# Combining expert outputs tile by tile: a selection of ones and zeros in float32r products, gates applied to the copies

## The chip, the cores and the metric

The kernel runs on one core of one Trainium2 chip. Its time is the device time of one launch in microseconds (us); of several runs the median is taken. Times inside the kernel come from one profiled execution.

## What is computed

The reference is one inference step of a two-layer backbone on two streams of 128 tokens each (256 tokens in all, width 1024). Each layer has a mixer part (attention, convolution, linear attention), which the change does not touch, and then a mixture of experts, which it does:

```python
def hier_moe(h, p):
    gp = jax.nn.softmax((h @ p['moe_wg'] + p['moe_bg']).astype(jnp.float32), axis=-1)
    gw, gi = lax.top_k(gp, 1)                       # one of 4 groups for each token
    el = (h @ p['moe_we'] + p['moe_be']).astype(jnp.float32).reshape(lead + (N_GROUPS, EXPERTS_PER_GROUP))
    el = jnp.take_along_axis(el, gi[..., None], axis=-2)[..., 0, :]
    ev, ei = lax.top_k(jax.nn.softmax(el, axis=-1), TOP_K)   # two of its 8 experts
    ev = ev / jnp.sum(ev, axis=-1, keepdims=True)
    ...
    hid = jax.nn.silu(jnp.einsum('bnd,edf->bnef', h, p['moe_w1'])) * jnp.einsum('bnd,edf->bnef', h, p['moe_w3'])
    return jnp.einsum('bnef,efd->bnd', hid * gate.astype(h.dtype)[..., None], p['moe_w2'])
```

There are 32 experts with 256 hidden units each. Each has three weight matrices of 1 MB (float32), so a layer reads 96 MB of expert weights. All data is float32.

## The kernel before

Only tokens that chose an expert are given to it. They are placed in tiles of 32 slots (CAP): 32 main tiles, one for each expert, and 15 spill tiles for experts with more than 32 tokens, 47 tiles (NT) in each layer, in a fixed order (ORDER): main tiles 0 to 4, then after each odd expert a spill tile. A spill tile's weights come by indirect DMA from GpSimd's queue, which leaves out the rows of a spill that nobody needs; the main experts' weights come from SP's queue. Four sets of weight buffers are used in turn (tile_set). A set is loaded again when PE has read it for the tile four places earlier.

In the loop over tiles i, PE issues in this order:

- up(i), line L1392: 16 products with 32 columns of stationary tokens and 256 moving columns of W1 or W3, in the four column groups of the array, into bank 4.
- spread(q), L1464 and L1467, in every fourth tile and the last: for the four tiles (a quad) it writes, on 32 rows for each tile, which slot each token has in the tile's expert, and each token's gate, into bank 7.
- down(i-1), L1423: 8 products with 32 stationary hidden columns. The outputs of a tile lie in bank 5 as four row blocks of 32 rows: block c has the output features 256c to 256c+255 of the 32 slots.
- turned(i), L1403: the two transposing products that bring up's result to features on rows, into bank 6.
- combine(q, r), L1435, from the sixth tile on: one fourth of the finished quad's combination into the output. Two products of 128 rows (4 tiles of 32 slots) by 128 columns (output features) by 256 tokens are added into bank r. Banks 0 to 3 hold the layer's whole output, features on rows.
- gathered(chunk, piece), L1364, in 20 of the 47 tiles (PIECE_AT): 8 float32r products that collect the tokens of later tiles into bank 7.

A float32 product shows as two instructions of each kind in the records, a float32r product as one. A float32 value is carried in float32r products as two parts, hi and lo.

ACT copies up's result (part, L938), applies SiLU (L942), copies two of the four row blocks of down's result into yS (L931, evacuate_high) and half of the gathered pieces (L953). DVE computes hid (L1920), copies the other two row blocks (L1912, evacuate_low), turns spread's result into the combination's matrix sT (combine_weights: L1894 an equality with the slot number, L1895 a multiplication by the gate), and copies the other gathered pieces (L1928). yS has a quad's 4 x 32 slots on its 128 rows and all 1024 features on its columns. In tile 0 DVE also does spill_tokens, spill_owners and spill_rows (L1844 to L1873), and in tile 1 spill_sets. After the loop come the gated residual (DVE, L1547), whose eight steps each wait for one of four increments of y_psum, and the next norm.

down(i) waits for the copies of tile i-1 (ys_ready, ya_ready), since bank 5 is the only one.

## Time and profile before

| what | value |
|---|---|
| median of 3 runs (lowest to highest) | 956.78 us (955.28 to 957.67) |
| the profiled execution's own time | 959.38 us |
| its span, first to last instruction | 957.6 us |
| mean granted TensorE clock | 0.944 of full speed |
| PE busy | 854.1 us, 89% of the span |
| DVE / ACT / POOL busy | 427.6 / 331.9 / 155.8 us |
| DMA read | 290.99 MB, mean 304 GB/s |
| chain that ended last | PE 64%, DVE 15%, DMA 12%, ACT 6% |

The loop over the tiles runs from 240.9 to about 497 us in layer 0 and from 705.0 to 940.7 us in layer 1. "Busy" for PE counts pipelined products, so it does not say that the array does useful work all that time; what counts below is the distance from one tile's first product to the next one's.

### The profile page before, as it was taken

The page shows a single profiled execution, that of the slowest core. Times are in us where ns is not written, and L with a number is a line of the kernel's source. Part 1 is how long each engine was busy: PE and PEld are TensorE (multiplying, and loading weights), DVE is VectorE, ACT ScalarE, POOL GpSimd, SP SyncE. Part 2 cuts the span into 40 slices and gives each one's busy share as a digit, 9 for nine tenths or more (in the row PEclk, how much of TensorE's full clock was granted, in tenths as well). Part 3 has the DMA queues.
Part 4 walks back from the last instruction along what each step waited for, and adds up shares of the span by engine and source line. Part 5 has one row for each costly group of instructions (what it writes and reads, how often), then busy time and mean ns, then how long its engine had stood idle before and what let it go on. Part 6 is the DMA issues. An engine that isn't in the chain of part 4 may idle for free.

```text
span 957.6 us, 20715 instructions
## 1 busy us (share of the span) xinstructions
PE 854.1 (89%) x8891; PEld 596.6 (62%) x8893; DVE 427.6 (45%) x930; ACT 331.9 (35%) x746; POOL 155.8 (16%) x168
## 2 busy tenths in 40 slices
PE   5599988996976999999997998979689999999996
PEld 3289636875544566665564984658566666665554
DVE  1357978434521233322345699861643323232225
ACT  2356415332321223232335751351422333223233
POOL 5000010000341222223400002000002222232410
PEclk9799979995998899999997998999789999999998
DMA  9954954874799999999991476563649999999961
GB/s 363 341 178 141 394 220 168 330 300 182 311 387 415 419 416 412 416 413 410 382 305 42 137 256 271 177 236 124 263 157 416 403 414 413 413 417 410 402 256 44
DMA packets 97974, 290.99 MB, mean 304 GB/s; under 512 B 24874, under 2 KB 50172, under 8 KB 80988
## 3 DMA queue, kind: packets, MB, share of 16 engines
q1 hardware_dynamic: 76566, 278.31, 74.4%
q0 software_dynamic: 18784, 9.81, 3.6%
q10 hardware_dynamic: 2534, 1.56, 0.5%
q8 instruction: 71, 1.16, 0.5%
q14 instruction: 19, 0.16, 0.0%
HBM read 376.19 MB, written 1.47 MB: 394 GB/s over the span
## 4 chain that ended last, share of the span: by engine, by line
PE 64%; DVE 15%; DMA 12%; ACT 6%; issue 2%; SPq 1%; ACTq 0%; DVEq 0%
PE bank L1392 15%; DMA ring<-in_moe_w 9%; PE bank L1423 8%; PE bank L1435 7%; PE bank L1058 6%; PE bank L1292 5%; PE bank L1364 5%; PE bank L1403 5%; DVE acc L1691 4%; DMA ada<-in_ada_w 3%; PE bank L1001 2%; PE bank L1464 1%; ACT hT L727 1%; DMA ring<-in_w_in 1%; PE bank L1201 1%
## 5 line engine op out<-in xcount | busy, mean ns | idle before, releaser
L1920 DVE TENSOR_TENSOR hid<-bank,act 128x64 f32<-128x64 f32 x94 | 21.1, 225 | 262.7 <-ACT act L942 262.7
L1435 PE MATMUL bank<-sT,hT 128*128 128x256 f32 (+1 forms) x384 | 102.4, 394 | 0.0
L1392 PE MATMUL bank<-later,hg 128*32 128x256 f32 x1536 | 94.4, 387 | 8.8 <-DMA later<-in_moe_w 8.5
L938 ACT ACTIVATE part<-bank 128x256 f32<-128x256 f32 x94 | 36.1, 384 | 189.1 <-PE bank L1392 189.1
L1392 PE MATMUL bank<-ring,hg 128*32 128x256 f32 x1472 | 89.4, 383 | 11.6 <-DMA ring<-in_moe_w 9.3
L696 POOL DMA_INDIRECT ring<-in_moe_w,row_up x28 | 28.3, 1012 | 323.3 <-DVE row_down L1873 249.1
L1912 DVE COPY hT<-bank 32x256 f32<-32x256 f32 x188 | 78.0, 415 | 5.8 <-PE bank L1423 2.5
L1403 PEld LDWEIGHTS bank<-cst,part 128*128 128x128 f32 x376 | 49.4, 191 | 40.2 <-ACT part L938 29.1
L1392 PEld LDWEIGHTS bank<-later,hg 128*32 128x32 f32 x1536 | 45.4, 111 | 45.8 <-issue 9.8
L931 ACT ACTIVATE hT<-bank 32x256 f32<-32x256 f32 x188 | 70.9, 377 | 6.6 <-PE bank L1423 3.1
L1392 PEld LDWEIGHTS bank<-ring,hg 128*32 128x32 f32 x1472 | 43.7, 109 | 46.4 <-DMA ring<-in_moe_w 10.9
L1435 PEld LDWEIGHTS bank<-sT,hT 128*128 128x128 f32 (+1 forms) x384 | 66.9, 192 | 6.4 <-issue 0.8
L942 ACT ACTIVATE act<-bank 128x64 f32<-128x64 f32 x94 | 21.1, 224 | 133.1 <-PE bank L1403 133.1
L1403 PE MATMUL bank<-cst,part 128*128 128x64 f32 x376 | 62.3, 289 | 1.0 <-ACT part L938 1.0
L1691 DVE SCALAR_TENSOR_TENSOR acc<-zp,convT,acc 128x256 f32<-128x256 f32 x120 | 61.8, 556 | 1.9
L1364 PE MATMUL bank<-Sr,tok_hi 128*128 128x256 f32 x192 | 58.6, 335 | 2.8 <-DVE Sr L1838 2.8
L1292 PE MATMUL bank<-mixT,ring 128*128 128x256 f32 x256 | 56.9, 381 | 2.9 <-DVE mixT L1761 1.8
L1058 PE MATMUL bank<-x_hi,win_hi 128*128 128x256 f32 x192 | 55.4, 289 | 1.8 <-DVE win_lo L1587 1.8
L1292 PEld LDWEIGHTS bank<-mixT,ring 128*128 128x128 f32 x256 | 48.1, 190 | 10.5 <-DVE mixT L1761 2.6
L1058 PE MATMUL bank<-x_lo,win_hi 128*128 128x256 f32 x192 | 54.3, 283 | 0.0
L1058 PE MATMUL bank<-x_hi,win_lo 128*128 128x256 f32 x192 | 54.3, 283 | 0.0
L1423 PE MATMUL bank<-later,hid 128*32 128x256 f32 x768 | 50.4, 379 | 2.2 <-DVE hT L1912 2.2
(353 smaller groups left out, 1492.4 us busy)
## 6 DMA issues: line engine op xcount, KB each, us to landing
later<-in_moe_w SPq DMA_DIRECT2D x96, 1024.0 KB, 11.3
ring<-in_moe_w SPq DMA_DIRECT2D x96, 1024.0 KB, 11.4
ring<-in_ada_w SPq DMA_DIRECT2D x40, 1024.0 KB, 8.4
ring<-in_w_in SPq DMA_DIRECT2D x14, 1024.0 KB, 9.0
ada<-in_ada_w SPq DMA_DIRECT2D x8, 1024.0 KB, 20.1
ring<-in_w_out SPq DMA_DIRECT2D x8, 1024.0 KB, 8.7
wuq<-in_mla_wuq POOLq DMA_DIRECT2D x2, 768.0 KB, 12.3
ring<-in_w_in SPq DMA_DIRECT2D x2, 640.0 KB, 15.8
```

The costliest lines, as they stand in the source:

```text
L696: pool.indirect_dma_start(expert_weights(i, m), None, up_rows[m].rearrange("l e (p k) n -> (l e p) (k n)", k=KT), bass.IndirectOffsetOnAxi ...
L931: ins = act.activation(yS[CAP * j:CAP * j + CAP, q % 2, c * 256:c * 256 + 256], B[5][CAP * c:CAP * c + CAP, 0:256], ACT.Copy)
L938: act.activation(part[:, par, :], B[4][:, 0:256], ACT.Copy).then_inc(part_ready.sem, 1)
L1058: ins = pe.matmul(out, weights, moving, start=(k == 0 and j == 0), stop=(k == KT - 1 and j == 2))
L1292: ins = pe.matmul(B[WOUT_BANKS[u]][:, f * T:f * T + T], w[:, k, f * P:f * P + P], mixT[:, k, :], start=(k == 4), stop=(k == 1))
L1364: ins = pe.matmul(bank[:, (k % 2) * 256:(k % 2) * 256 + 256], tok[:, s, k, :], Sr[:, chunk % 2, s, :], start=(n == 0), stop=(n == 3))
L1392: ins = pe.matmul(B[4][CAP * c:CAP * c + CAP, 0:256], hg[:, buf, k + c % 2, c0:c0 + CAP], w[c // 2][:, (k + c % 2) * 256:(k + c % 2) * 256 ...
L1403: ins = pe.matmul(B[6][:, m * 2 * CAP:(m + 1) * 2 * CAP], part[:, i % 2, m * P:m * P + P], cst[:, C_SEL:C_SEL + 2 * CAP], start=True, stop ...
L1423: ins = pe.matmul(B[5][CAP * c:CAP * c + CAP, 0:256], hid[:, i % 2, m * CAP:m * CAP + CAP], w[:, m * D + c * 256:m * D + c * 256 + 256], s ...
L1435: ins = pe.matmul(B[r][:, j * T:j * T + T], yS[rows, q % 2, (2 * r + j) * P:(2 * r + j + 1) * P], sT[rows, q % 2, :], start=False, stop=Fa ...
L1691: ins = dve.scalar_tensor_tensor(acc[:, m, :, :], src, w, acc[:, m, :, :], ALU.mult, ALU.add)
L1912: ins = dve.tensor_copy(yS[CAP * j:CAP * j + CAP, q % 2, c * 256:c * 256 + 256], B[5][CAP * c:CAP * c + CAP, 0:256])
```

## The change

- The outputs of a tile are no longer copied into the rows of a quad. They stay in the four row blocks in which down leaves them: ACT copies all of bank 5 (128 x 256) in one instruction, multiplied by a gate for each row, as the float32r part y_hi; DVE then subtracts y_hi from the gated bank for the rest, y_lo.
- spread runs for every tile. It repeats the tile's 32 slots on all four row blocks (128 rows): one product for the places, two for the gates (hi and lo), all float32r.
- choose(i) on DVE takes the place of combine_weights: an equality gives taken (ones and zeros, float32r), and a product with a sum along the tokens gives the gate of each slot (gates). It runs before hid(i).
- combine(i) takes the place of combine(q, r): for each of two halves of a block's features, for y_hi and y_lo, and for each of the four row blocks, one float32r product of 32 rows x 128 columns x 256 tokens into bank c, 16 products for each tile. It is issued for tile i-2 in tile i's turn.
- On ACT evacuate_high(i-1) moves ahead of SiLU(i); on DVE evacuate_low(i-1) moves ahead of hid(i) and waits for y_hi.
- The float32r copies need a few more tiles (mains, gateT_hi, gateT_lo, taken, y_hi, y_lo). hT no longer holds yS.

```diff
-QUAD = 4
-NQ = -(-NT // QUAD)
+SELS = 3
...
-    for q in range(NQ):
-        for j in range(min(QUAD, NT - QUAD * q)):
-            kind, n = ORDER[QUAD * q + j]
-            c[CAP * j:CAP * j + CAP, C_SLOT + q] = (CAP * n if kind == SPILL else 0) + np.arange(CAP) + 1
+    for q in range(NSP + 1):
+        c[:, C_SLOT + q] = CAP * max(q - 1, 0) + i % CAP + 1
...
+            taken = sb("taken", [P, SELS, T], F32R, routed)
+            y_hi, y_lo = (sb(f"y_{part}", [P, 2, 256], F32R, routed) for part in ("hi", "lo"))
...
-        sT = sb("sT", [P, 2, T])
-        placeT = sb("placeT", [NE, 2, T])
-        gateT = sb("gateT", [NE, T])
-        owners = sb("owners", [NE, 16])
+        placeT = sb("placeT", [NE, 2, T], F32R)
+        gateT_hi = sb("gateT_hi", [NE, T], F32R)
+        gateT_lo = sb("gateT_lo", [NE, T], F32R)
+        owners = sb("owners", [NE, 16], F32R)
+        gates = sb("gates", [P, SELS])
...
-        yS = hT[:, :, :].rearrange("p (a k) t -> p a (k t)", a=2)
+        gated = hT[:, 7, :]
         r8 = part[:, :, :].rearrange("p a n -> p (a n)").rearrange("p (b s i j) -> p b s i j", b=4, s=NS, i=EG)
-        owner = sT[:, :, :].rearrange("p a t -> p (a t)").rearrange("p (q e) -> p q e", q=16)
+        owner = hT[:, 4:6, :].rearrange("p a t -> p (a t)").rearrange("p (q e) -> p q e", q=16)
...
+            act.wait_ge(cst_landed, 16)
+            act.activation(mains[:, :], cst[0:NE, C_ID:C_ID + NE], ACT.Copy)
...
-                act.activation(placeT[:, MAIN, :], B[7][0:NE, 0:T], ACT.Copy)
-                act.activation(gateT[:, :], B[7][0:NE, T:2 * T], ACT.Copy).then_inc(placeT_ready.sem, 1)
+                act.activation(gateT_hi[:, :], B[7][0:NE, T:2 * T], ACT.Copy)
+                act.activation(placeT[:, MAIN, :], B[7][0:NE, 0:T], ACT.Copy).then_inc(placeT_ready.sem, 1)
 
                 def evacuate_high(i):
 
-                    q, j = i // QUAD, i % QUAD
-                    if j == 0 and q > 1:
-                        act.wait_ge(*mixed.at(l, q - 1))
                     act.wait_ge(*down_psum.at(l, i + 1))
-                    for c in (2, 3):
-                        ins = act.activation(yS[CAP * j:CAP * j + CAP, q % 2, c * 256:c * 256 + 256],
-                                             B[5][CAP * c:CAP * c + CAP, 0:256], ACT.Copy)
-                    ins.then_inc(ya_ready.sem, 1)
+                    act.wait_ge(*chosen_ready.at(l, i + 1))
+                    if i > 1:
+                        act.wait_ge(*mixed.at(l, i - 1))
+                    act.activation(y_hi[:, i % 2, :], B[5][:, 0:256], ACT.Copy, scale=gates[:, i % SELS:i % SELS + 1]).then_inc(yhi_ready.sem, 1)
...
                 for i in range(NT):
...
                     act.activation(part[:, par, :], B[4][:, 0:256], ACT.Copy).then_inc(part_ready.sem, 1)
+                    if i > 0:
+                        evacuate_high(i - 1)
...
                                    ACT.Silu).then_inc(silu_ready.sem, 1)
-                    if i > 0:
-                        evacuate_high(i - 1)
...
-                        pe.wait_ge(*ys_ready.at(l, i))
-                        pe.wait_ge(*ya_ready.at(l, i))
+                        pe.wait_ge(*ylo_ready.at(l, i))
...
-                def combine(q, r):
-
-                    rows, tiles = quad_rows(q), min(QUAD * q + QUAD, NT)
-                    if r == 0:
-                        pe.wait_ge(*ys_ready.at(l, tiles))
-                        pe.wait_ge(*ya_ready.at(l, tiles))
-                        pe.wait_ge(*sT_ready.at(l, q + 1))
+                def combine(i):
+
+                    pe.wait_ge(*chosen_ready.at(l, i + 1))
+                    pe.wait_ge(*ylo_ready.at(l, i + 1))
                     for j in range(2):
-                        ins = pe.matmul(B[r][:, j * T:j * T + T], yS[rows, q % 2, (2 * r + j) * P:(2 * r + j + 1) * P], sT[rows, q % 2, :],
-                                        start=False, stop=False, skip_group_check=True)
-                    if q == NQ - 1:
-                        ins.then_inc(y_psum.sem, 1)
-                    elif r == 3:
+                        for y in (y_hi, y_lo):
+                            for c in range(4):
+                                rows = slice(CAP * c, CAP * c + CAP)
+                                ins = pe.matmul(B[c][:, j * T:j * T + T], y[rows, i % 2, j * P:j * P + P], taken[rows, i % SELS, :],
+                                                start=False, stop=False, skip_group_check=True)
+                                if i == NT - 1 and j == 1 and y is y_lo:
+                                    ins.then_inc(y_psum.sem, 1)
+                    if i < NT - 1:
...
-                def spread(q):
-
-                    pe.wait_ge(*placeT_ready.at(l, 2))
-                    pe.wait_ge(*rows_ready.at(l, 1))
-                    tiles = ORDER[QUAD * q:QUAD * q + QUAD]
-                    for j, (kind, n) in enumerate(tiles):
-                        whose = cst[0:NE, C_ID + n:C_ID + n + 1] if kind == MAIN else owners[:, n:n + 1]
-                        pe.matmul(B[7][CAP * j:CAP * j + CAP, 0:T], whose.broadcast_to([NE, CAP]), placeT[:, kind, :], start=True, stop=True)
-                    for j, (kind, n) in enumerate(tiles):
-                        whose = cst[0:NE, C_ID + n:C_ID + n + 1] if kind == MAIN else owners[:, n:n + 1]
-                        ins = pe.matmul(B[7][CAP * j:CAP * j + CAP, T:2 * T], whose.broadcast_to([NE, CAP]), gateT[:, :],
-                                        start=True, stop=True)
-                    ins.then_inc(spread_psum.sem, 1)
+                def spread(i):
+
+                    kind, n = ORDER[i]
+                    pe.wait_ge(*placeT_ready.at(l, 1 if i < 2 else 2))
+                    pe.wait_ge(*gateT_ready.at(l, 1))
+                    if kind == SPILL:
+                        pe.wait_ge(*rows_ready.at(l, 1))
+                    if i > 0:
+                        pe.wait_ge(*chosen_ready.at(l, i))
+                    whose = (mains if kind == MAIN else owners)[:, n:n + 1].broadcast_to([NE, P])
+                    pe.matmul(B[7][:, 0:T], whose, placeT[:, kind, :], start=True, stop=True)
+                    pe.matmul(B[7][:, T:2 * T], whose, gateT_hi[:, :], start=True, stop=False)
+                    pe.matmul(B[7][:, T:2 * T], whose, gateT_lo[:, :], start=False, stop=True).then_inc(spread_psum.sem, 1)
 
                 before = None
                 for i in range(NT):
                     up(i)
-                    if i % QUAD == QUAD - 1 or i == NT - 1:
-                        if before:
-                            pe.wait_ge(*piece_copied(*before))
-                        spread(i // QUAD)
+                    if before:
+                        pe.wait_ge(*piece_copied(*before))
+                    spread(i)
                     if i > 0:
                         down(i - 1)
                     turned(i)
-                    if i > QUAD:
-                        combine((i - 1) // QUAD - 1, (i - 1) % QUAD)
+                    if i > 1:
+                        combine(i - 2)
                     if i == 1:
+                        pe.wait_ge(*chosen_ready.at(l, 2))
                         spills_turned()
+                    before = None
                     if i in PIECE_AT:
                         chunk, piece = PIECE_AT[i]
                         pe.wait_ge(*sr_ready.at(l, chunk + 1))
-                        if before is None:
-                            pe.wait_ge(*placeT_ready.at(l, 2))
-                        else:
-                            pe.wait_ge(*piece_copied(*before))
-                        if i >= QUAD - 1:
-                            pe.wait_ge(*sT_ready.at(l, (i + 1) // QUAD))
+                        pe.wait_ge(*chosen_ready.at(l, i + 1))
                         gathered(chunk, piece, B[7])
                         before = chunk, piece
                 down(NT - 1)
-                for i in range(NT, QUAD * NQ + QUAD + 1):
-                    combine((i - 1) // QUAD - 1, (i - 1) % QUAD)
+                combine(NT - 2)
+                combine(NT - 1)
...
-                def combine_weights(q):
-
-                    rows = quad_rows(q)
-                    if q > 1:
-                        dve.wait_ge(*mixed.at(l, q - 1))
-                    dve.wait_ge(*spread_psum.at(l, q + 1))
-                    link(dve.tensor_scalar(sT[rows, q % 2, :], B[7][rows, 0:T], cst[rows, C_SLOT + q:C_SLOT + q + 1], None, ALU.is_equal))
-                    dve.tensor_tensor(sT[rows, q % 2, :], B[7][rows, T:2 * T], sT[rows, q % 2, :], ALU.mult).then_inc(sT_ready.sem, 1)
+                def choose(i):
+
+                    kind, n = ORDER[i]
+                    slot = C_SLOT + (n + 1 if kind == SPILL else 0)
+                    if i >= SELS:
+                        dve.wait_ge(*mixed.at(l, i - SELS + 1))
+                    dve.wait_ge(*spread_psum.at(l, i + 1))
+                    link(dve.tensor_scalar(taken[:, i % SELS, :], B[7][:, 0:T], cst[:, slot:slot + 1], None, ALU.is_equal))
+                    dve.scalar_tensor_tensor(gated, B[7][:, T:2 * T], 1.0, taken[:, i % SELS, :].bitcast(F32), ALU.mult, ALU.mult,
+                                             accum_out=gates[:, i % SELS:i % SELS + 1]).then_inc(chosen_ready.sem, 1)
...
+                dve.wait_ge(*placeT_ready.at(l, 1))
+                dve.tensor_tensor(gateT_lo[:, :], B[7][0:NE, T:2 * T], gateT_hi[:, :].bitcast(F32), ALU.subtract).then_inc(gateT_ready.sem, 1)
...
-                    for c in (0, 1):
-                        ins = dve.tensor_copy(yS[CAP * j:CAP * j + CAP, q % 2, c * 256:c * 256 + 256],
-                                              B[5][CAP * c:CAP * c + CAP, 0:256])
-                    ins.then_inc(ys_ready.sem, 1)
+                    dve.wait_ge(*yhi_ready.at(l, i + 1))
+                    dve.scalar_tensor_tensor(y_lo[:, i % 2, :], B[5][:, 0:256], gates[:, i % SELS:i % SELS + 1],
+                                             y_hi[:, i % 2, :].bitcast(F32), ALU.mult, ALU.subtract).then_inc(ylo_ready.sem, 1)
...
-                        combine_weights(i // QUAD)
+                    choose(i)
+                    if i > 0:
+                        evacuate_low(i - 1)
```

## Rows read from the trace of the kernel before

**Rows 1.** Waits of PE in layer 1's loop: total us, times, longest.

```profile
PE bank L1392 <- ACT hg L953: 1.6, 2, 0.8
PE bank L1392 <- DMA ring<-in_moe_w: 1.0, 1, 1.0
PE bank L1403 <- ACT part L938: 0.5, 1, 0.5
```

**Rows 2.** Chain that ended last, in time: start us, us.

```profile
813.76 1.86 PE bank L1392 x32
818.94 1.86 PE bank L1392 x32
825.24 1.86 PE bank L1392 x32
```

**Rows 3.** Stretches of the two loops; last three columns: clock, DMA share, GB/s.

```profile
320.00:455.00 135.00, 132.91 (x1706) 84.89 (x1705) 39.54 (x104) 40.20 (x115) 36.18 (x37) 1.00 1.02 414
...
705.00:894.00 189.00, 185.43 (x2399) 119.26 (x2398) 62.35 (x170) 59.30 (x164) 49.59 (x50) 1.00 1.01 403
...
925.00:930.00 5.00, 5.00 (x66) 3.32 (x63) 1.06 (x3) 1.41 (x5) 0.00 (x0) 1.00 0.15 61
```

**Rows 4.** Timeline of PE, layer 0: start us, us, line, tiles, count, wait.

```profile
289.88 3.46 PE L1392 MATMUL bank<-later,hg 128*32 128x256 f32 x32 [7.91 <-DMA later<-in_moe_w]
```

**Rows 5.** Timeline of PE, layer 1: a tile with spread, then one without.

```profile
759.94 1.93 PE L1392 MATMUL bank<-ring,hg 128*32 128x256 f32 x32
...
762.80 1.07 PE L1423 MATMUL bank<-ring,hid 128*32 128x256 f32 x16
...
765.30 1.93 PE L1392 MATMUL bank<-later,hg 128*32 128x256 f32 x32
767.05 1.05 PE L1423 MATMUL bank<-ring,hid 128*32 128x256 f32 x16
768.03 0.66 PE L1403 MATMUL bank<-cst,part 128*128 128x64 f32 x4
768.53 1.08 PE L1435 MATMUL bank<-sT,hT 128*128 128x256 f32 x4
769.54 1.93 PE L1392 MATMUL bank<-later,hg 128*32 128x256 f32 x32
```

**Rows 6.** Timeline of PE, layer 0: the products of a gathered piece.

```profile
421.46 0.28 PE L1364 MATMUL bank<-Sr,tok_lo 128*128 128x256 f32 x1
...
422.17 0.28 PE L1364 MATMUL bank<-Sr,tok_lo 128*128 128x256 f32 x1
```

**Rows 7.** Timeline of PE, layer 1's mixer: 64 products of 64 x 32.

```profile
573.76 1.15 PE L1149 MATMUL bank<-kdec,la 64*32 64x128 f32 x64 [0.56 <-ACT sg L832]
```

**Rows 8.** Timeline of the weight loads (PEld), layer 1.

```profile
772.26 0.52 PEld L1403 LDWEIGHTS bank<-cst,part 128*128 128x128 f32 x4 [0.41 <-ACT part L938]
```

**Rows 9.** Groups by line, 764 to 894 us: count | busy us, mean ns.

```profile
L938 ACT ACTIVATE part<-bank 128x256 f32<-128x256 f32 x26 | 10.0, 384 | 48.1 <-PE bank L1392 48.1
...
L1928 DVE COPY hg<-bank 128x512 f32<-128x512 f32 x6 | 4.2, 692 | 2.7 <-PE bank L1364 2.7
...
L1894 DVE TENSOR_SCALAR sT<-bank,cst 128x256 f32<-128x256 f32 x6 | 2.9, 484 | 14.6 <-PE bank L1467 14.6
```

**Rows 10.** Timeline of all engines, start of layer 1's loop.

```profile
711.52 1.93 PE L1392 MATMUL bank<-ring,hg 128*32 128x256 f32 x32
...
713.31 0.25 DVE L1873 TENSOR_TENSOR row_down<-rowf,owned 128x16 uint32<-128x16 f32 x2
...
714.55 1.07 PE L1423 MATMUL bank<-later,hid 128*32 128x256 f32 x16 [1.09 <-DVE hT L1912]
```

**Rows 11.** Timeline of all engines, end of layer 1's loop.

```profile
934.56 0.66 PE L1403 MATMUL bank<-cst,part 128*128 128x64 f32 x4
...
937.77 5.45 PE L1435 MATMUL bank<-sT,hT 128*128 128x256 f32 x24
...
940.67 4.23 DVE L1547 SCALAR_TENSOR_TENSOR xT<-bank,modB,xT 128x128 f32<-128x128 f32 x16 [1.92 <-PE bank L1435]
```

More of the change, by code:

```diff
@@ L44 @@
 C_ID, C_ONE, C_BLK, C_TF, C_TB, C_MF, C_MB, C_ROT, C_COS, C_SIN, C_T8, C_T4, C_IOTA, C_CUM, C_THR, C_Q, C_ROW, C_SEL, C_SLOT, C_END = (
-    0, 128, 256, 384, 512, 640, 768, 896, 928, 1056, 1184, 1248, 1264, 1520, 1584, 1592, 1608, 1616, 1680, 1692)
+    0, 128, 256, 384, 512, 640, 768, 896, 928, 1056, 1184, 1248, 1264, 1520, 1584, 1592, 1608, 1616, 1680, 1696)
 W_Q, W_K, W_V, W_G, W_GF, W_A, W_B, W_CQ, W_CKV, W_KR = 0, 256, 512, 768, 1024, 1056, 1312, 1568, 1824, 1952
@@ L61 @@
 WOUT_BANKS = (3, 6, 1, 2)
-ACT_STEPS, DVE_STEPS, DVE_FIRST = 6, 99, 3
+ACT_STEPS, DVE_STEPS, DVE_FIRST = 6, 134, 3
 W1, W3, W2 = range(3)
@@ L119 @@
 PIECES = 4
-QUAD = 4
-NQ = -(-NT // QUAD)
+SELS = 3
 PIECE_AT = {at + j: (chunk, j) for chunk, at in zip(range(1, 6), (2, 6, 14, 22, 28)) for j in range(PIECES)}
-def quad_rows(q):
-    return slice(0, CAP * min(QUAD, NT - QUAD * q))
 def tile_place(kind, n):
@@ L246, in build @@
         xn = sb("xn", [P, KT, T])
+        with ExitStack() as routed:
+            taken = sb("taken", [P, SELS, T], F32R, routed)
+            y_hi, y_lo = (sb(f"y_{part}", [P, 2, 256], F32R, routed) for part in ("hi", "lo"))
         hT = sb("hT", [P, KT, T])
@@ L267, in build @@
         zero = sb("zero", [P, 512], BF16)
+        mains = sb("mains", [NE, NE], F32R)
         ckv_out = sb("ckv_out", [P, KV_RANK])
@@ L396, in build @@
         dve_chain = signal("dve_chain", DVE_STEPS, DVE_FIRST)
-        spare = sem("spare")
         init_done = sem("init_done")
@@ L508, in build @@
         placeT_ready = signal("placeT_ready", 2)
+        gateT_ready = signal("gateT_ready")
         tok_psum = signal("tok_psum", 4)
@@ L521, in build @@
         down_psum = signal("down_psum", NT)
-        ys_ready = signal("ys_ready", NT)
-        ya_ready = signal("ya_ready", NT)
-        spread_psum = signal("spread_psum", NQ)
-        sT_ready = signal("sT_ready", NQ)
-        mixed = signal("mixed", NQ - 1)
-        def held(eng):
-            eng.sem_inc(spare, 1)
+        yhi_ready = signal("yhi_ready", NT)
+        ylo_ready = signal("ylo_ready", NT)
+        spread_psum = signal("spread_psum", NT)
+        chosen_ready = signal("chosen_ready", NT)
+        mixed = signal("mixed", NT - 1)
         block = ctx.enter_context(nc.Block())
@@ L1903, in _ @@
                 dve.tensor_copy(cumS[:, :], B[5][:, 0:2 * NE]).then_inc(cum_ready.sem, 1)
+                dve.wait_ge(*placeT_ready.at(l, 1))
+                dve.tensor_tensor(gateT_lo[:, :], B[7][0:NE, T:2 * T], gateT_hi[:, :].bitcast(F32), ALU.subtract).then_inc(gateT_ready.sem, 1)
                 def evacuate_low(i):
-                    q, j = i // QUAD, i % QUAD
-                    if j == 0 and q > 1:
-                        dve.wait_ge(*mixed.at(l, q - 1))
-                    dve.wait_ge(*down_psum.at(l, i + 1))
-                    for c in (0, 1):
-                        ins = dve.tensor_copy(yS[CAP * j:CAP * j + CAP, q % 2, c * 256:c * 256 + 256],
-                                              B[5][CAP * c:CAP * c + CAP, 0:256])
-                    ins.then_inc(ys_ready.sem, 1)
+                    dve.wait_ge(*yhi_ready.at(l, i + 1))
+                    dve.scalar_tensor_tensor(y_lo[:, i % 2, :], B[5][:, 0:256], gates[:, i % SELS:i % SELS + 1],
+                                             y_hi[:, i % 2, :].bitcast(F32), ALU.mult, ALU.subtract).then_inc(ylo_ready.sem, 1)
                 for i in range(NT):
-                    if i % QUAD == QUAD - 1 or i == NT - 1:
-                        combine_weights(i // QUAD)
+                    choose(i)
+                    if i > 0:
+                        evacuate_low(i - 1)
                     dve.wait_ge(*silu_ready.at(l, i + 1))
@@ L1922, in _ @@
                                       act1[:, i % 2, :].rearrange("p (m n) -> p m n", m=2), ALU.mult).then_inc(hid_ready.sem, 1)
-                    if i > 0:
-                        evacuate_low(i - 1)
                     if i in PIECE_AT and PIECE_AT[i][1] % 2 == 0:
```

## The prediction, made before the changed kernel was run

> **What bounds the kernel now.** I read the page first: PE is busy 89% of the span, so the question is which stretches of PE are paced by PE itself. The change touches only the two loops over tiles, so I looked at the waits of PE there, at the chain in time, at the stretches with their DMA rate, and then at single tiles on PE's timeline.
>
> PE hardly waits in layer 1's loop: 1.0 us for a weight and 1.6 us for a gathered piece in 236 us [rows 1]. The chain runs from one up to the next, and the distances fall on few values: 5.18 us with a gathered piece and 6.30 us with a piece and a spread [rows 2], 5.36 us with a spread alone, 4.24 us with neither [rows 5]. So PE sets the pace there, and each tenth of a us that is added to a tile is paid 47 times. In layer 0 the weights are late until about tile 12 (a wait of 7.91 us at tile 8 [rows 4]); from 320 us on it is as in layer 1 [rows 3]. That makes 35 + 47 = 82 tiles on PE's pace.
>
> The second bound is near: the DMA engines are full in both stretches, 414 and 403 GB/s, and in layer 1 they fall quiet at about 926 us, 15 us before the loop's end [rows 3]. So PE time that is saved is soon taken back by weights, and PE time that is added is paid in full. The change can lose much more than it can win.
>
> **What a tile costs PE, by pieces** [rows 5]. Up takes 1.75 us to down when nothing stands between (8 groups of four products in four column groups, 0.219 us each). Down to turned is 0.98, turned to combine 0.50, combine to the next up 1.01. Down and combine each stream four such steps, 0.875 us, so 0.11 to 0.13 us is left where the shape of the tiles in the array changes: 128x32 to 128x128 and back. A spread costs 762.80 - 759.94 - 1.75 = 1.11 us: 0.875 of streaming, and again 0.12 for each of two changes of shape. I take 0.12 for any change of shape. A float32r product of 256 columns costs (422.17 - 421.46)/6 = 0.118 us [rows 6].
>
> **Spread.** Before: 12 x 1.11 in 47 tiles. After: in each tile 3 x 0.118 + 2 x 0.12 = 0.59 us. For layer 1 that is 47 x 0.59 - 12 x 1.11 = +14.4 us; for the 35 tiles of layer 0, with 9 spreads before, 20.7 - 10.0 = +10.7.
>
> **Combine.** Before: 0.875 us of streaming in tiles 5 to 45 (tile 46's and the rest belong to the tail). After: 16 float32r products of 32 rows, in four row groups and into four banks. No row shows four row groups at once. Lower bound: all four run together, 4 x 0.118 = 0.47 us. Upper bound: one after another, 16 x 0.118 = 1.89. The nearest row is the mixer's 64x32 products [rows 7]: 64 products of 128 float32 columns, about 0.11 us each (half of 0.219), are all done in 1.15 us. One at a time would be 7.0 us, so more than six run at once on average: more than four column groups can give, so the two row groups of that shape do run together. I therefore take 0.47. The combination now also has a shape of its own after turned: +0.12 per tile, and once more before a gathered piece (which followed combine in the same shape): +0.12. Layer 1: 44 x (0.47 + 0.12) - 41 x 0.875 + 20 x 0.12 = -7.5 us. Layer 0 from tile 12: 34 x (0.59 - 0.875) + 12 x 0.12 = -8.3.
>
> The Trainium skill, page "TensorE: Matmul & The Clock Gate", section "Measured speedup vs the span model", gives 3.07 times for four row groups, not 4; no run here shows that figure. By it a combine would take an estimated 1.89 / 3.07 = 0.61 us and the sum below would be 11 us higher; I use the row.
>
> **Copies and choose, hidden.** After up(i) starts (0), spread ends at about 2.2, down(i-1) at 3.3, turned(i) at 3.9, combine at 4.5. ACT's gated copy of 128x256 costs what part costs, 0.38 us; DVE's operations of this size cost 0.48 [rows 9]. So ACT copies at about 3.5 to 3.9, DVE subtracts at 3.95 to 4.45, and down(i), the next to need it, comes at 4.5 + 2.3 = 6.8. Choose runs at about 2.5 to 3.6, and a gathered piece, which waits for it because of bank 7, comes at 4.5. A gathered piece's copy, 0.69 us on DVE, must be over before the next spread; it is at about 6.5, against 4.5 + 1.06 + 1.87 = 7.4. DVE's sum per tile, three operations and a share of the pieces' copies, is about 2 of 4.5 us. I cost all this at nothing. The cover is 0.9 us or more everywhere; gone, each tenth late would cost 82 tenths.
>
> **Start of a layer.** Choose(1) stands behind spill_rows on DVE, which ends at 713.31 + 0.25 = 713.56 [rows 10]. It takes two operations of 0.48 [rows 9] and ends at about 714.6; PE, which now waits for it before it transposes the spills (0.3 us, since it uses bank 7), can start up(2) at 714.9 instead of 711.52: +3.4. Queued behind it are evacuate_low(0) and hid(1); down(1) waited 1.1 us for them anyway [rows 10], so +2.3 stays. Spread(0) falls into the wait of 0.5 us for ACT's part(0) [rows 1] (-0.5). In layer 0 the full DMA queue hides most of the same delay: between 0 and 2.3, I take 1.
>
> **Tail.** From the last turned to the residual took 940.67 - 934.56 = 6.1 us, because 24 float32 records of combination were left, 12 of them ahead of the first step of the residual [rows 11]. After: hid is ready at about 1.3, down to 2.5, gated copy to 2.95, subtraction to 3.5, combine(46) to 4.3. That is -1.8 per layer.
>
> **Sum.** Layer 1: 14.4 - 7.5 + 2.3 - 0.5 - 1.8, less the 1.0 us wait for a weight that a later PE no longer has: +5.9. Layer 0: 10.7 - 8.3 + 1 - 1.8, less about 2 of such waits: -0.4. Together about +5 us: 964.4 us for the profiled execution (959.38 before), and 956.78 + 5 = 962 beside the median of the runs, which lies 2.6 us under the profiled one.
>
> **Rivals.**
> *Row groups overlap only in part.* For: only two at once are in a row [rows 7], and each product needs its own 128-column weight load, which float32 loads in turned show (0.52 - 0.19)/3 = 0.11 us apart [rows 8]; if only two loads go on at a time, 16 of them need 0.9. Against: in the mixer's row the loads kept up. Two groups at a time: 0.94 us, +0.47 x 82 = +39, 1000 us; the cases between fill 968 to 1000. The Trainium skill's 3.07, above, lies here, at an estimated 973.
> *No overlap.* 1.89 us, +1.42 x 82 = +116: 1078 us. The row of the mixer speaks against it.
> *Choose becomes the wait.* If DVE's copies and slot sets push choose 0.5 us past its slack, the 32 gathered tiles of the PE-paced stretches pay +16: 978.
> *Faster.* The place is the change of shape. If the new 32-row shapes cost nothing on entering and leaving (their weight loads going ahead during the product before), three changes of 0.12 fall away in 82 tiles and one more in 32: -33, which would be 929. But DMA was full until 926 in layer 1, and the tail needs about 4 us more, so no more than some 10 us per layer can be won: about 940. It decides the sign once a change of shape costs under 0.10.
>
> **How the numbers follow.** Chances: forecast 0.60 (own range 954 to 968), part overlap 0.20, none 0.08, choose late 0.05, faster 0.07. The range of 952 to 990 leaves out no overlap, the upper end of part overlap and most of faster, about 0.18. A measurement of this kernel tells 0.3% (2.9 us) from no change: below 953.9 lie 0.07 and 0.06 of the forecast's case; within it 0.19, all of the forecast's; above 959.7 the other 0.35 of it and 0.33 of the three slow cases.
>
> **What would show it.** Right: ups 4.5 us apart in every tile without a gathered piece and 5.6 with one; 16 combine products starting within 0.5 us; spread to down about 0.47; up(2) of layer 1 some 7 us after up(1); no wait of PE for DVE or ACT in mid-loop. Wrong: combine's products 0.06 or 0.12 us apart, a tile at 5 or 6 us, PE waiting for choose, or waits for weights that grow since PE got ahead of them.

## The result and the profile after

The changed kernel takes 977.25 us (median of 4 runs, 976.17 to 984.69), the kernel before 957.22 beside it (955.28 to 958.94): a ratio of 1.0215, with an interval of 1.0188 to 1.0243. That is 20 us slower where +5 was forecast. The profiled execution took 976.17 us against 959.38; its +16.8 are what the traces can show.

The first part of the page (busy us, share of the span, instructions): PE is at 90% after 89%, the other engines stay far below it.

```profile
PE 874.6 (90%) x9917; PEld 606.6 (62%) x9919; DVE 453.3 (47%) x1072; ACT 305.9 (31%) x653; POOL 156.1 (16%) x168
```

Where the 16.8 us lie, by the starts of up on PE's timelines of both kernels:

| stretch | before | after | difference | forecast |
|---|---|---|---|---|
| start to up(0) of layer 0 | 240.93 | 242.01 | +1.1 | 0 |
| layer 0, up(0) to up(46) | 246.29 | 251.01 | +4.7 | +1.4 |
| up(46) to up(0) of layer 1 | 217.74 | 215.61 | -2.1 | -1.8 |
| layer 1, up(0) to up(46) | 225.75 | 239.87 | +14.1 | +7.7 |
| up(46) to the end of the span | 26.88 | 25.88 | -1.0 | -1.8 |

Waits of PE in layer 1's loop and behind it (total us, times, longest), which answer to [rows 1]. The wait for a weight is gone; the waits for gathered pieces are the same 1.6 us. The 2.4 us ahead of the spills stand at the start, the 1.9 us behind the loop. In mid-loop nothing waits for choose, for the copies or for the rounding remainders; the one wait for y_lo (0.5) is that of the last tile.

```profile
PE bank L1444 <- DVE hT L1882: 2.4, 1, 2.4
PE bank L972 <- ACT xn L709: 1.9, 1, 1.9
PE bank L1383 <- ACT hg L944: 1.6, 2, 0.8
PE bank L1425 <- DVE y_lo L1898: 0.5, 1, 0.5
```

The same two stretches as in [rows 3] (last three columns: clock, DMA share, GB/s). PE is now busy 135.0 of 135 us in layer 0 (132.9 before), and the DMA engines have fallen from 414 to 405 and from 403 to 370 GB/s. PE sets the pace more than before, and in layer 1 the weights are ahead of it.

```profile
320.00:455.00 135.00, 135.00 (x1946) 85.40 (x1945) 45.96 (x141) 31.73 (x84) 35.85 (x36) 1.00 1.02 405
705.00:894.00 189.00, 184.83 (x2584) 119.05 (x2582) 68.74 (x213) 45.68 (x117) 43.68 (x44) 1.00 0.95 370
```

One tile of layer 1 on PE's timeline, which answers to [rows 5]: 771.30 to 775.97, 4.67 us. From tile 2 of layer 1 and tile 11 of layer 0 on, every tile without a gathered piece takes that and every one with a piece 5.81, but for two of layer 1 that wait 0.8 for a piece's copy.

```profile
771.30 1.93 PE L1383 MATMUL bank<-ring,hg 128*32 128x256 f32 x32
773.16 0.38 PE L1457 MATMUL bank<-placeT,mains 32*128 32x256 f32 x1
773.38 0.27 PE L1458 MATMUL bank<-gateT_hi,mains 32*128 32x256 f32 x1
773.50 0.27 PE L1459 MATMUL bank<-gateT_lo,mains 32*128 32x256 f32 x1
773.70 1.07 PE L1413 MATMUL bank<-ring,hid 128*32 128x256 f32 x16
774.70 0.66 PE L1394 MATMUL bank<-cst,part 128*128 128x64 f32 x4
775.29 0.39 PE L1425 MATMUL bank<-taken,y_hi 32*128 32x256 f32 x4
775.51 0.28 PE L1425 MATMUL bank<-taken,y_lo 32*128 32x256 f32 x4
775.63 0.28 PE L1425 MATMUL bank<-taken,y_hi 32*128 32x256 f32 x4
775.75 0.28 PE L1425 MATMUL bank<-taken,y_lo 32*128 32x256 f32 x4
775.97 1.93 PE L1383 MATMUL bank<-later,hg 128*32 128x256 f32 x32
```

| piece | forecast | measured |
|---|---|---|
| up to spread | 1.87 | 1.86 |
| spread to down | 0.47 | 0.54 |
| down to turned | 0.98 | 1.00 |
| turned to combine | 0.62 | 0.59 |
| combine to up | 0.60 | 0.68 |
| tile | 4.54 | 4.67 |

The four groups of combine start 0.22, 0.12 and 0.12 apart, each of four products: the four row groups run together. What is too long is the first step in each 32-row shape, 0.22 in place of 0.12, in spread (773.16 to 773.38) as in combine (775.29 to 775.51). The weight loads of the same stretch show what stands there:

```profile
773.16 0.18 PEld L1457 LDWEIGHTS bank<-placeT,mains 32*128 32x128 f32 x1 [0.41 <-issue]
773.27 0.18 PEld L1458 LDWEIGHTS bank<-gateT_hi,mains 32*128 32x128 f32 x1
...
775.29 0.19 PEld L1425 LDWEIGHTS bank<-taken,y_hi 32*128 32x128 f32 x4
775.40 0.19 PEld L1425 LDWEIGHTS bank<-taken,y_lo 32*128 32x128 f32 x4
```

The second load begins 0.11 us ahead of its product (773.27, 773.38), under the product before it. The first begins with its product (773.16, 775.29): at the change of shape no load has gone ahead, and some 0.10 us of it are paid.

### The profile page after: what moved, and what is told of

The parts are those of the page before. It is cut to its first block, busy times and chain, and to the rows that moved or that the text cites. A ratio compares the mean times of both kernels' runs of the same rounds, so it can differ in the third digit from the quotient of the medians.

```text
span 974.4 us, 23044 instructions
## 1 busy us (share of the span) xinstructions
PE 874.6 (90%) x9917; PEld 606.6 (62%) x9919; DVE 453.3 (47%) x1072; ACT 305.9 (31%) x653; POOL 156.1 (16%) x168
## 3 DMA queue, kind: packets, MB, share of 16 engines
q0 software_dynamic: 18784, 9.81, 3.6%
## 4 chain that ended last, share of the span: by engine, by line
PE 69%; DVE 15%; DMA 6%; ACT 6%; issue 2%; POOL 1%; SPq 1%; ACTq 0%; DVEq 0%; POOLq 0%
PE bank L1383 17%; PE bank L1413 9%; PE bank L1049 6%; PE bank L1425 6%; PE bank L1283 5%; PE bank L1355 5%; PE bank L1394 5%; DVE acc L1677 4%; PE bank L1457 3%; DMA later<-in_moe_w,row_up 3%; DMA ada<-in_ada_w 3%; ACT hT L719 1%; PE bank L972 1%; DMA ring<-in_w_in 1%; PE bank L992 1%
## 5 line engine op out<-in xcount | busy, mean ns | idle before, releaser
L1881 DVE TENSOR_SCALAR taken<-bank,cst 128x256 fp32r<-128x256 f32 x94 | 45.5, 484 | 246.4 <-PE bank L1459 246.4
L924 ACT ACTIVATE y_hi<-bank,gates 128x256 fp32r<-128x256 f32 x94 | 44.6, 474 | 110.4 <-DVE hT L1882 102.4
L1898 DVE SCALAR_TENSOR_TENSOR y_lo<-bank,gates,y_hi 128x256 fp32r<-128x256 f32 x94 | 45.5, 484 | 50.0 <-ACT y_hi L924 50.0
L1425 PE MATMUL bank<-taken,y_hi 32*128 32x256 f32 x752 | 59.0, 328 | 1.0 <-DVE y_lo L1898 1.0
L1355 PE MATMUL bank<-Sr,tok_hi 128*128 128x256 f32 x192 | 55.3, 318 | 2.8 <-DVE Sr L1824 2.8
L1355 PE MATMUL bank<-Sr,tok_lo 128*128 128x256 f32 x192 | 50.6, 294 | 0.0
L1413 PE MATMUL bank<-ring,hid 128*32 128x256 f32 x736 | 49.3, 385 | 0.1
```

The lines of the kernel that those rows point to most:

```text
L924: act.activation(y_hi[:, i % 2, :], B[5][:, 0:256], ACT.Copy, scale=gates[:, i % SELS:i % SELS + 1]).then_inc(yhi_ready.sem, 1)
L1355: ins = pe.matmul(bank[:, (k % 2) * 256:(k % 2) * 256 + 256], tok[:, s, k, :], Sr[:, chunk % 2, s, :], start=(n == 0), stop=(n == 3))
L1413: ins = pe.matmul(B[5][CAP * c:CAP * c + CAP, 0:256], hid[:, i % 2, m * CAP:m * CAP + CAP], w[:, m * D + c * 256:m * D + c * 256 + 256], s ...
L1425: ins = pe.matmul(B[c][:, j * T:j * T + T], y[rows, i % 2, j * P:j * P + P], taken[rows, i % SELS, :], start=False, stop=False, skip_group ...
L1881: link(dve.tensor_scalar(taken[:, i % SELS, :], B[7][:, 0:T], cst[:, slot:slot + 1], None, ALU.is_equal))
L1898: dve.scalar_tensor_tensor(y_lo[:, i % 2, :], B[5][:, 0:256], gates[:, i % SELS:i % SELS + 1], y_hi[:, i % 2, :].bitcast(F32), ALU.mult, A ...
```

## The experiments

All run on PE-paced stretches of the same loops, so the distance from up to up is the sharpest measure; it repeats within 0.02 us from tile to tile.

### e1_together: spread behind combine, and the piece ahead of turned

Nothing is left out. From spread(3) on, spread(i + 1) follows combine(i - 2) in the same 32-row shape, and the gathered piece stands ahead of turned, which shares its 128x128 shape. ACT's and DVE's copies of the piece move ahead accordingly, and choose(i + 1) stands behind hid(i).

```diff
                     up(i)
...
-                    spread(i)
+                    if i < 3:
...
+                        spread(i)
                     if i > 0:
                         down(i - 1)
-                    turned(i)
-                    if i > 1:
-                        combine(i - 2)
...
                         gathered(chunk, piece, B[7])
                         before = chunk, piece
+                    turned(i)
...
+                    if i > 1:
+                        combine(i - 2)
+                        if i < NT - 1:
...
+                            spread(i + 1)
```

> The same products as the changed kernel, in another order: in tile i the gathered piece stands ahead of turned (both 128x128), and spread(i+1) stands right behind combine(i-2) (both 32x128), so that up and down (both 128x32) follow each other and a tile changes its shape three times, not five (with a gathered piece three, not six). Theory: the loss is the changes of shape into 32-row tiles, each about 0.11 us of draining and 0.10 us of weight load that nothing covers. Then a tile falls from 4.67 to about 4.36 us, one with a piece from 5.81 to about 5.30, and the whole from 977 by up to 32 us, to about 945, unless the weights then come too late. Rival 1: the loss is the streaming of the added products, which is the same here: then the tile stays within 0.05 us of 4.67 and the time within 4 us of 977. Rival 2: the weights' transfer is the floor for every order: the tiles get shorter, but waits for weights take back what is gained beyond some 10 us for each layer, and the time stays above 940.

962.59 us (10 runs) against 958.03 for the kernel before: 1.005, from 1.003 to 1.007. The tiles fell to 4.32 and 5.28 us, by 0.35 and 0.53. PE's timeline of a tile with a piece:

```profile
832.29 0.39 PE L1355 MATMUL bank<-Sr,tok_hi 128*128 128x256 f32 x1
...
833.35 0.56 PE L1394 MATMUL bank<-cst,part 128*128 128x64 f32 x4
833.83 0.39 PE L1425 MATMUL bank<-taken,y_hi 32*128 32x256 f32 x4
...
834.29 0.28 PE L1425 MATMUL bank<-taken,y_lo 32*128 32x256 f32 x4
834.41 0.27 PE L1457 MATMUL bank<-placeT,mains 32*128 32x256 f32 x1
834.53 0.27 PE L1458 MATMUL bank<-gateT_hi,mains 32*128 32x256 f32 x1
```

Spread now follows combine 0.12 us behind its last group (834.29, 834.41), and its first step is 0.12, not 0.22. The extra of the first step belongs to the change of shape and not to spread's products; nor is it the price of spread's semaphore waits, which stand ahead of it here too. Over 50 tiles without and 32 with a piece the distances promise 50 x 0.35 + 32 x 0.53 = 34 us. The median gained 14.7, the profiled span 10.9. The rest went into waits for weights: 19.5 us in layer 0's loop, where the changed kernel has 7.3, and 7.7 in layer 1's, where it has none:

```profile
PE bank L1383 <- DMA ring<-in_moe_w: 6.0, 4, 3.4
...
PE bank L1383 <- DMA later<-in_moe_w: 1.7, 1, 1.7
```

### e2_split: one change of shape more

Nothing is left out. Half of combine's products stand ahead of turned, half behind, so the array goes into and out of combine's shape twice.

```diff
                         down(i - 1)
+                    if i > 1:
+                        combine(i - 2, (0,))
                     turned(i)
                     if i > 1:
-                        combine(i - 2)
+                        combine(i - 2, (1,))
```

> The changed kernel with combine cut in two: its first 8 products stand ahead of turned, the other 8 behind it. The products are the same; a tile has one change into the 32-row shape and one out of it where it had one change less in all (four changes between down and the next up, not three). Theory (a change costs 0.1 to 0.2 us): a tile goes from 4.67 to about 4.87 us, the time up by about 17 us over the changed kernel's 977. Rival (only streaming counts): tile 4.67, time within 3 us of 977.

One run: the span is 991.3 us, the tiles 4.87 and 6.02, +0.20 and +0.21. Over 82 tiles 0.20 makes 16.4 us, and the span grew by 16.9. PE's timeline:

```profile
805.94 0.39 PE L1425 MATMUL bank<-taken,y_hi 32*128 32x256 f32 x4
806.16 0.28 PE L1425 MATMUL bank<-taken,y_lo 32*128 32x256 f32 x4
806.37 0.66 PE L1394 MATMUL bank<-cst,part 128*128 128x64 f32 x4
806.96 0.39 PE L1425 MATMUL bank<-taken,y_hi 32*128 32x256 f32 x4
807.18 0.28 PE L1425 MATMUL bank<-taken,y_lo 32*128 32x256 f32 x4
807.40 0.39 PE L1355 MATMUL bank<-Sr,tok_hi 128*128 128x256 f32 x1
```

The first group takes 0.22 in either half, the second 0.21 or 0.22 with the way out. The same 16 products cost 0.20 us more because of where they stand. So what a tile pays above its streaming goes with the changes of shape.

### e3_row_order: the four products of a row group behind one another

Nothing is left out. Only the order of the loops in combine changes, so that neighbours in the instruction stream are in the same row group.

```diff
-                    for j in range(2):
-                        for y in (y_hi, y_lo):
-                            for c in range(4):
+                    for c in range(4):
+                        for j in range(2):
+                            for y in (y_hi, y_lo):
```

> The changed kernel with the 16 products of a combine in another order: the four of one row group one behind the other, then the next row group's. Nothing else is changed. If four row groups run together only because products for different row groups stand next to each other, the combine goes from 0.68 us to nearly that of one product after another, 16 x 0.118 = 1.9 us, less what overlaps where one row group ends and the next begins: a tile of 5.5 to 5.9 us, and the time at 1050 to 1080 us. If the array sorts the products out by itself, or they do not overlap at all, the tile stays at 4.67 us and the time at 977.

One run: tiles of 4.70 and 5.84 us, +0.03 each; my theory fell. PE's timeline:

```profile
806.72 0.42 PE L1425 MATMUL bank<-taken,y_hi 32*128 32x256 f32 x4
806.95 0.32 PE L1425 MATMUL bank<-taken,y_lo 32*128 32x256 f32 x4
...
807.18 0.32 PE L1425 MATMUL bank<-taken,y_lo 32*128 32x256 f32 x4
807.43 0.38 PE L1355 MATMUL bank<-Sr,tok_hi 128*128 128x256 f32 x1
```

The starts stand as before, four at a time 0.12 apart: each row group works through its own products, whatever their order. In the records the first products of the four groups start 0.013 us apart (0.003 in the changed kernel), although three products of the same group stand between them in the program. The overlap of the row groups does not hang on the order that the kernel writes. The order is not what brings the span to 987.2 us: of the 12.8 us above the changed kernel 2.0 lie ahead of layer 0's loop and 2.4 between the loops, and up(12) of layer 0 is 6.5 us late (326.95 against 320.49, the 2.0 included), since PE ran at a granted clock of 0.50 from 304 to 315 us (0.87 in the changed kernel), behind its wait of 6.9 us for a weight. The tiles' +0.03 makes another 2.7 in layer 1. Why the first parts differ was not followed up.

### e4_late_rows: the spills' row numbers two tiles later

Nothing is left out. The step that stands ahead of choose(1) on DVE moves behind tile 2, with scratch of its own.

```diff
                     if i == 0:
                         spill_tokens()
                         spill_owners()
-                        spill_rows()
...
                     if i == 2:
+                        spill_rows()
                         slot_sets(2)
```

> The changed kernel with spill_rows moved from tile 0 to tile 2 on DVE (its scratch has a tile of its own). Theory: at a layer's start PE waits for choose(1), which stands behind spill_rows; up(2) then comes some 4.5 us after up(1), where it was 6.8, in both layers. In layer 1, which PE paces from the start, 2 us stay; in layer 0 the wait for weights at tiles 8 to 10 takes it back: 975 us in all. Rival: the indirect weight loads of the first spill tile wait for spill_rows and come too late at tile 6 or 9: no gain, or up to 5 us lost.

One run: up(2) comes 4.49 us after up(1) in both layers, not 6.82, and layer 1's loop from up(0) to up(46) takes 237.59 us, not 239.87. That is the 2.3 us of the forecast, taken away alone. But the span is 981.2 us: in layer 0 the row numbers also release the indirect weight loads, and tile 9 waits for one:

```profile
305.50 3.64 PE L1384 MATMUL bank<-later,hg 128*32 128x256 f32 x32 [13.68 <-DMA later<-in_moe_w,row_up]
```

The changed kernel waits 7.01 there. Up(12) of layer 0 comes at 328.17 in place of 320.49, and 7.7 us late it stays.

### e5_early: as e1_together, with the start mended

Nothing is left out. To the order of e1_together it adds that spread and choose run one tile later throughout (spread(i) behind combine(i - 2), choose(i - 1) in tile i), so that at the start the spills are turned as soon as choose(0) is done; the row numbers stay where they are.

```diff
-                    spread(i)
+                    if i in (0, 2, 3):
...
+                        spread(max(i - 1, 0))
...
                     if i == 1:
-                        pe.wait_ge(*chosen_ready.at(l, 2))
+                        pe.wait_ge(*chosen_ready.at(l, 1))
                         spills_turned()
...
-                    choose(i)
+                    if i != 1:
+                        choose(max(i - 1, 0))
```

> As the first experiment (pieces ahead of turned, spread behind combine), but spread(i) and choose(i) come one tile later, at the end of tile i, which the gated copy of tile i still meets; and in tiles 0 to 3 choose(1) and the other operations no longer stand ahead of what up(2) waits for: the spills are transposed as soon as choose(0) is done. Theory: in the first experiment PE had got ahead of the weights, and what was left of its loss against the kernel before was the start of the loop, which also releases the loads later. Then up(2) comes about 3.6 us after up(1) (6.8 there), up(4) some 3 to 4 us sooner, layer 1's loop is 3 to 4 us shorter, layer 0's 0 to 3 us; the time is about 955 us, level with the kernel before or just under it. Rival: the transfer's own pace is all that counts from tile 14 on; the start is then taken back in waits for weights, and the time stays at 960 to 963 us.

958.81 us (12 runs) against 958.86: 0.9994, from 0.9971 to 1.0017. Up(2) comes 3.53 us after up(1), as in the kernel before. All of the loss is undone, and nothing is won, though its tiles of 4.32 and 5.28 us are shorter than before's mean (4.24 and 5.18, with 12 spreads of 1.11 over 47 tiles 4.52 and 5.46): PE waits for weights, here in layer 0's loop, with DMA at 408 GB/s:

```profile
PE bank L1383 <- DMA later<-in_moe_w: 11.1, 5, 7.2
PE bank L1383 <- DMA ring<-in_moe_w: 10.7, 5, 3.3
```

In layer 1's loop such waits make 5.4 us, and a wait can cost more than its length: behind the two longest (2.0 and 2.3 us, before up at 850.3 and 896.5 us) PE ran at a granted clock of 0.50 (1.2 GHz) for a stretch, and the next tiles took 6.65 in place of 5.28 and 5.96 in place of 4.32. A wait of 2.4 us in layer 0, before up at 438.1, was followed by a tile of 4.32 at full clock. Tiles 2 and 3 are also 2.3 us longer together than in the kernel before (13.45 against 11.14), 1.4 of it a wait of the gathered piece for choose.

### e6_quarter: three quarters of combine taken away

As e5_early, but of the 16 products of a tile's combination 12 are left out, except in the last tile, so that the sums lack the second half of the features and the low parts.

```diff
-                    for j in range(2):
-                        for y in (y_hi, y_lo):
+                    for j in range(2) if i == NT - 1 else (0,):
+                        for y in (y_hi, y_lo) if i == NT - 1 else (y_hi,):
```

> The kernel of the run above with 4 of the 16 products of each combine left out but the last tile's: only y_hi and the first half of each block's features is summed (4 products kept, 12 left out), so that the output lacks the rest. PE's time for a tile falls by 12 products in four row groups, 3 x 0.118 = 0.35 us, to about 3.97 us. If PE set the pace, the time would fall by about 82 x 0.35 = 29 us. If the weights set it, as the waits of the first experiment say, most of that comes back as waits for weights: the time falls by 4 to 12 us.

One run: 958.12 us, the span 956.3 against 958.0 of e5_early, less than the 4 to 12 us that I expected. A tile without a piece falls by 0.34 to 3.98, one with a piece from 5.28 to about 5.2, which over 50 and 32 tiles could give some 20 us; the span gives 1.7. A tile with a piece gains little because spread now comes up against the copy of the piece, which ends at 790.23 us in one such tile, where spread starts at 790.29. PE's waits for weights grow instead, in layer 0's loop from 22.8 to 26.6 us with DMA at 409 GB/s, in layer 1's from 5.4 to 14.2 us:

```profile
PE bank L1383 <- DMA ring<-in_moe_w: 11.7, 6, 3.7
...
PE bank L1383 <- DMA later<-in_moe_w: 2.5, 2, 1.9
```

Layer 1 is no clean comparison, though. With the wrong sums of layer 0, a spill has to be loaded there that no other run loads: over the whole kernel the indirect queue moved 12.95 MB in place of e5_early's 9.81. Layer 0 reads the same weights in both: its loop fell by 4.2 us, 3.6 of them from up(12) on, where its 22 tiles without and 12 with a piece could give 8.4. So once PE's tile is at about 4.3 us, the weights take back more than half of what a cheaper combination saves; that they would take all of it in layer 1 is not shown.

## Why the prediction was right in sign and short in size

Measured at 977, the kernel lies above the forecast's own case (954 to 968). It lies within 952 to 990 because that range was widened for rivals, and their mechanisms did not occur: that much is luck.

**What bounds the loops: right.** PE time that was added was paid in full (e2_split), PE time that was taken away was in large part given back to the weights (e1_together, e5_early, e6_quarter). The full DMA engines of [rows 3], from which the rival "faster" had its cap, are what e5_early and e6_quarter run into, and sooner than the cap said: they end level with the kernel before, 18 us above the 940 that it allowed.

**The four row groups: right.** Sixteen products start in four steps of 0.12 us, as [rows 7] had let me hope. The figure of the Trainium skill, page "TensorE: Matmul & The Clock Gate", section "Measured speedup vs the span model", 3.07 times for four row groups with products of 512 columns, does not show in the steady steps here, of 256 columns: they are four in 0.12 us, and one took 0.118 in [rows 6]. With the first step's extra the ratio is 16 x 0.118 / (0.47 + 0.10) = 3.3. The rivals "part overlap" and "no overlap" are out, though the result lies near the 973 of the Trainium skill's figure and near the 978 of "choose late": a time near a rival's is no evidence for it, and neither mechanism is in the trace.

**The change of shape: the step that failed.** "I take 0.12 for any change of shape" was read from how late the next group starts [rows 5]; what its first step then costs beyond a steady one was put at nothing. In shapes of 32 columns that is little (up's first step is 0.24 us in place of 0.22), and turned's was hidden in its own 0.50. Into the new shape of 32 rows by 128 columns a change takes 0.11 (up to spread) or 0.09 (turned to combine) and then another 0.10 in the first step: about 0.20. Per tile that is +0.07 in spread and +0.08 in combine, less 0.02 elsewhere, and +0.08 in a tile with a piece, whose first step in its shape is also 0.22. Over 82 tiles and 32 pieces: 82 x 0.13 + 32 x 0.08 = 13 us more, 18 with the 5 forecast. e1_together shows that the extra goes with the change, e2_split that another change brings it again. The Trainium skill, page "TensorEngine Tiling (Array Packing)", section "Key Properties", says that a change of tiling mode drains the engine; the traces agree in so far as each change costs the 0.09 or 0.11 us above. That the 0.10 is the first weight load, with nothing to run under, is read from the load's row and not tested by itself. The hint was in [rows 8]: the first of turned's loads begins with its product there too. One place of the kernel before speaks for the load without a change of shape. Combine follows turned in the same shape, but turned's products have 64 columns and follow each other as fast as their loads, 0.11 us apart. Combine's first load begins only 0.06 us ahead of its product (768.53 in [rows 5]), and its first step takes 0.27 us in place of 0.22:

```profile
768.47 0.73 PEld L1435 LDWEIGHTS bank<-sT,hT 128*128 128x128 f32 x4
```

**Copies and choose hidden: right.** ACT's gated copy takes 0.474 us where I assumed 0.38, and that changes nothing: in mid-loop PE never waits for it. From the page's costliest groups:

```profile
L924 ACT ACTIVATE y_hi<-bank,gates 128x256 fp32r<-128x256 f32 x94 | 44.6, 474 | 110.4 <-DVE hT L1882 102.4
```

**The start of a layer: right in layer 1, wrong in layer 0.** "Some 7 us after up(1)" is 6.82. The timeline of all engines, which answers to [rows 10]: choose follows the row numbers, and the spills wait 2.43 us for it.

```profile
716.97 0.26 DVE L1859 TENSOR_TENSOR row_down<-rowf,owned 128x16 uint32<-128x16 f32 x2
717.14 0.48 DVE L1881 TENSOR_SCALAR taken<-bank,cst 128x256 fp32r<-128x256 f32 x1
...
718.15 0.39 PE L1444 MATMUL bank<-cst,over 128*32 128x128 f32 x2 [2.43 <-DVE hT L1882]
718.47 1.93 PE L1383 MATMUL bank<-ring,hg 128*32 128x256 f32 x32
```

e4_late_rows takes it away and layer 1 gains just 2.3 us. In layer 0 I took +1 from between 0 and 2.3. Up(12) came at 320.71 before and at 320.49 after, though up(0) was 1.1 us later: the late weights of tiles 8 to 11 took up all of it. That is the part in which the prediction was too high, by some 2 us.

**The tail: right.** From the last turned to the residual it took 4.4 us (951.91 to 956.32; forecast 4.3, before 6.1 [rows 11]). The copy and the subtraction stand where they were put. The timeline of all engines:

```profile
951.91 0.66 PE L1394 MATMUL bank<-cst,part 128*128 128x64 f32 x4
...
954.44 0.48 ACT L924 ACTIVATE y_hi<-bank,gates 128x256 fp32r<-128x256 f32 x1 [1.55 <-PE bank L1413]
954.95 0.48 DVE L1898 SCALAR_TENSOR_TENSOR y_lo<-bank,gates,y_hi 128x256 fp32r<-128x256 f32 x1 [1.78 <-ACT y_hi L924]
...
956.32 4.23 DVE L1533 SCALAR_TENSOR_TENSOR xT<-bank,modB,xT 128x128 f32<-128x128 f32 x16 [0.89 <-PE bank L1425]
...
958.23 5.41 PE L972 MATMUL bank<-xn,cst 128*128 128x256 f32 x16 [1.90 <-ACT xn L709]
```

**A slip in the sum.** Spread(1) counts twice in layer 1, among the 47 and within the 3.4 of the start: +0.6. The first table's forecast also leaves the last tile's spread (0.59 in place of 1.11) in the loops, though it runs behind up(46): -0.5 for each loop.

**What stays open.** Layer 1's loop is 6.4 us over its forecast where the tiles make 7.6; this was not followed up. The 1.1 us ahead of layer 0's loop are within what executions differ by: up(0) comes between 240.8 and 244.0 us in the eight traces. The medians differ by 3 us more than the profiled executions do, since before's lies 2.2 us above its median and after's 1.1 below.

## What to carry to other kernels

Price each change of the array's tiling for its own pair of shapes, from the first product's step and the start of its weight load, and put work of one shape side by side: here the same products cost a tile 0.35 us less in one order and 0.20 more in another. Before cheapening an engine's work, see which supply is full beside it; two versions with tiles 0.35 and 0.7 us shorter than the changed kernel's ended within 2 us of each other, with the DMA engines full in both. A step that is late only at one place (the start of layer 0) can cost nothing, and moving it can delay a DMA that hangs on it.

## What the runs showed of the hardware that was not expected

**A shorter tail can cost clock.** Before, PE was still at the combination when the residual began, and the sums of squares behind it ran at a granted clock of 1.00 (2.4 GHz). Now PE stands idle for 1.90 us ahead of them. Stretches of the kernel after (busy us of PE, PEld, DVE, ACT, POOL, then clock, DMA share, GB/s):

```profile
956.00:958.00 2.00, 0.33 (x12) 0.12 (x4) 1.68 (x7) 0.46 (x1) 0.00 (x0) 1.00 0.00 0
958.00:961.00 3.00, 2.77 (x8) 2.26 (x9) 2.55 (x10) 1.85 (x4) 0.00 (x0) 0.63 0.00 0
```

and of the kernel before, in the same work:

```profile
943.00:945.00 2.00, 2.00 (x11) 1.74 (x10) 1.90 (x8) 1.19 (x3) 0.00 (x0) 1.00 0.00 0
```

The mean of 0.63 lies between the two levels, so the clock was at 1.2 GHz for most of that stretch, and the 16 products took 5.41 us in place of 3.69. In layer 0 of the same execution the same idle time stands ahead of them, the clock stayed at 1.00, and they took 4.17:

```profile
502.75 4.17 PE L972 MATMUL bank<-xn,cst 128*128 128x256 f32 x16 [1.90 <-ACT xn L709]
```

There they begin 0.5 us sooner behind the residual than before (1.90 against 2.38) and end as far behind it (6.07). So the clock's price is 5.41 - 4.17 = 1.2 us: the +1.2 behind the residual of layer 1, and the reason why the last stretch of the first table gained 1.0 where the same tail of layer 0 gained 2.1. In the seven traces with the new combination, two layers each, PE stands idle for 1.6 to 1.9 us at this place; in 10 of the 14 the clock fell and the products took 5.1 to 6.8 us, in 4 it stayed and they took 4.17. What decides between the two is not shown.

**The order of products among row groups hardly matters.** Four row groups overlapped nearly as well when their products were written one group after another (4.70 against 4.67 us, e3_row_order).
